# A hybrid decoder layer: the transpose of x in blocks 0 to 2 moved from TensorE to VectorE and DMA

## The edit

In blocks 0 to 2 x is turned in two steps. VectorE transposes each 128x512 tile in blocks of 32x32 into a new tile `xt` (stage `turn`). When the four tiles of a group are turned, SyncE issues 16 transfers from SBUF to SBUF, in two batches of eight, that put the blocks at their partitions in `xp` (`turn_out`). `xp` lies where `xdd_lo` lies. Scaling (`xdd_scale`), high parts and low parts (`xdd_parts`) then run on quarters of a group's channels, which come in another order than before; adding to the state puts them back. These stages and the state product stand units later in the list. B, and all of block 3, are turned on TensorE as before. In the diff "..." marks what is left out.

```diff
 STRIP = 32
+TURNS = T // STRIP
+BLOCKS_IN = P // STRIP
...
         order += due.get((i, "silu"), []) + due.get((i, "group state"), []) + due.get((i, "tr"), [])
+        order += due.get((i, "turn"), [])
         if slot[0] == "project":
             _, b, g, t = slot
             order.append(("conv", b, g, t))
             due[i + 1, "silu"] = [("silu", b, g, t)]
-            due[i + 2, "tr"] = [("cb", g) if t == "C" else ("tr", b, g, t)]
-            if b < LAST:
-                due[i + 2, "parts"] = [("bt_parts", b, g) if t == "B" else ("xdd_parts", b, g, t)]
+            if b == LAST or t == "B":
+                due[i + 2, "tr"] = [("cb", g) if t == "C" else ("tr", b, g, t)]
+            if b < LAST and t == "B":
+                due.setdefault((i + 2, "parts"), []).append(("bt_parts", b, g))
+            elif b < LAST:
+                if (b, g) == (0, 0) or t == GT - 1:
+                    due.setdefault((i + 1, "turn"), []).append(("turn", b, g, t))
+                elif t == GT - 2:
+                    due[i + 2, "turn"] = [("turn", b, g, t)]
+                else:
+                    due.setdefault((i + 3 - t, "parts"), []).append(("turn", b, g, t))
                 if t == GT - 1:
-                    due[i + 4, "group state"] = [("state_mm", b, g, t), ("state", b, g)]
+                    for a in range(BLOCKS_IN):
+                        due.setdefault((i + 6 + a // 2, "turn_out"), []).append(("turn_out", b, g, a))
+                    for n, some in ((3, (0,)), (4, (1, 2)), (5, (3,))):
+                        if (b, g) == (LAST - 1, GROUPS - 1) and n == 5:
+                            n = 4
+                        due.setdefault((i + n, "parts"), []).extend(
+                            [("xdd_scale", b, g, a) for a in some] + [("xdd_parts", b, g, a) for a in some])
+                    if (b, g) == (LAST - 1, GROUPS - 1):
+                        due[i + 5, "group state"] = [("state_mm", b, g, t), ("state", b, g)]
+                    else:
+                        due[i + 6, "group state"] = [("state_mm", b, g, t)]
+                        due.setdefault((i + 7, "parts"), []).append(("state", b, g))
             elif t in X_TILES:
                 due[i + 3, "state"] = [("state_mm", b, g, t)]
                 if t == GT - 1:
                     due[i + 3, "state"].append(("state", b, g))
         elif slot[0] in consumer:
             order.append((consumer[slot[0]],) + slot[1:])
+        order += due.get((i, "turn_out"), [])
         order += due.get((i, "parts"), []) + due.get((i, "state"), []) + after.get(slot, [])
     return order
...
         conv_out = [sb(f"conv_out{s}", [P, T]) for s in range(CONV_SLOTS)]
...
-        bt = [sb(f"bt{s}", [P, T]) for s in range(2)]
+        bt_at = base[0]
+        base[0] += 2 * KB
+        bt = [None, sb("bt1", [P, T])]
...
+        xt = sb("xt", [P, TURNS, GT, STRIP], at=bt_at)
...
-        cbs = [sb(f"cbs{s}", [P, OC, P]) for s in range(2)]
+        base[0] += 2 * KB
...
         xdd_hi = sb("xdd_hi", [P, NC, GC], F32R, at=own_at)
         xdd_lo = sb("xdd_lo", [P, NC, GC], F32R, at=own_at + 8 * KB)
+        xp = sb("xp", [P, NC, GC], at=own_at + 8 * KB)
...
+        cbs = [sb(f"cbs{s}", [P, OC, P], at=late_at + (6 + s) * KB) for s in range(2)]
+        bt[0] = sb("bt_first", [P, T], at=late_at + 11 * KB)
...
+                    b, g, a = args
+                    if a == 0:
+                        sp.wait_ge(turned.sem, turned.at(b, g, GT - 1))
+                        if group_before(b, g, 1):
+                            sp.wait_ge(state_psum.sem, state_psum.at(*group_before(b, g, 1), GT - 1))
+                    src = xt[strip(a)].rearrange("p (c r) t i -> p c r (t i)", r=BLOCKS_IN)
+                    for r in range(BLOCKS_IN):
+                        sp.dma_start(xp[strip(r), :, chunk(a)], src[:, :, r]).then_inc(turn_in[a].sem, 16)
...
                         if before >= 0 and CONVS[before][2] != "C":
-                            act.wait_ge(tr_psum.sem, tr_psum.at(*CONVS[before]))
+                            done = tr_psum if CONVS[before][0] == LAST or CONVS[before][2] == "B" else turned
+                            act.wait_ge(done.sem, done.at(*CONVS[before]))
...
                 elif kind == "xdd_parts":
-                    b, g, t = args
-                    act.wait_ge(xdd_full.sem, xdd_full.at(b, g, t))
-                    if t == 0 and group_before(b, g, 1):
+                    b, g, a = args
+                    act.wait_ge(xdd_scaled.sem, xdd_scaled.at(b, g, a))
+                    if a == 0 and group_before(b, g, 1):
                         act.wait_ge(state_psum.sem, state_psum.at(*group_before(b, g, 1), GT - 1))
-                    act.activation(xdd_hi[:, :, chunk(t)], by_chunk(xdd[X_TRS.index(args) % 2]), ACT.Copy)\
+                    act.activation(xdd_hi[:, :, chunk(a)], xp[:, :, chunk(a)], ACT.Copy)\
                         .then_inc(xdd_hi_done.sem, 1)
...
                     b, g, t = args
                     act.wait_ge(tr_psum.sem, tr_psum.at(b, g, t))
+                    if g == 1:
+                        for arrived in turn_in:
+                            act.wait_ge(arrived.sem, arrived.at(LAST - 1, GROUPS - 1))
...
-                        done = xdd_lo_done if X_TRS[n - 2][0] < LAST else state_psum
-                        dve.wait_ge(done.sem, done.at(*X_TRS[n - 2]))
-                    nw = NC - 1 if b == LAST else NC
-                    if b == LAST:
-                        if g and t == 0:
-                            dve.wait_ge(y_diag_psum.sem, y_diag_psum.at(g - 1, OC - 1))
-                        cols = chunk(t)
-                        for c in range(OC):
-                            ps = src[:, PC + c]
-                            dve.tensor_tensor(heads(xdt[:, c, cols]), ps, per_head(tok_dt[:, c, hh], HD), ALU.mult)
-                            dve.tensor_tensor(heads(xsk[:, c, cols]), ps, per_head(dskip[:, hh], HD), ALU.mult)
+                        dve.wait_ge(state_psum.sem, state_psum.at(*X_TRS[n - 2]))
+                    nw = NC - 1
+                    if g and t == 0:
+                        dve.wait_ge(y_diag_psum.sem, y_diag_psum.at(g - 1, OC - 1))
+                    cols = chunk(t)
+                    for c in range(OC):
+                        ps = src[:, PC + c]
+                        dve.tensor_tensor(heads(xdt[:, c, cols]), ps, per_head(tok_dt[:, c, hh], HD), ALU.mult)
+                        dve.tensor_tensor(heads(xsk[:, c, cols]), ps, per_head(dskip[:, hh], HD), ALU.mult)
                     weight = w_tok[b % 2][:, 0:nw, hh].unsqueeze(3).to_broadcast([P, nw, HT, HD])
                     dve.tensor_tensor(dst[:, 0:nw], src[:, 0:nw], weight, ALU.mult).then_inc(xdd_full.sem, 1)
...
+                elif kind == "turn":
+                    b, g, t = args
+                    dve.wait_ge(silu_done.sem, silu_done.at(b, g, t))
+                    if t == 0 and group_before(b, g, 1):
+                        for arrived in turn_in:
+                            dve.wait_ge(arrived.sem, arrived.at(*group_before(b, g, 1)))
+                    dve.transpose(xt[:, :, t], conv_dst(b, g, t)[:].rearrange("p (n i) -> p n i", i=STRIP))\
+                        .then_inc(turned.sem, 1)
+                elif kind == "xdd_scale":
+                    b, g, a = args
+                    part = by_turn(xp[:, :, chunk(a)])
+                    of = w_tok[b % 2][:, :, g * HG:(g + 1) * HG].rearrange("p c (t h) -> p c t h", h=HT)
+                    weight = of[:, :, :, a * STRIP // HD].unsqueeze(3).to_broadcast([P, NC, GT, STRIP])
+                    dve.wait_ge(turn_in[a].sem, turn_in[a].at(b, g))
+                    dve.tensor_tensor(part, part, weight, ALU.mult).then_inc(xdd_scaled.sem, 1)
                 elif kind == "bt_parts":
                     b, g = args
                     dve.wait_ge(bt_hi_done.sem, bt_hi_done.at(b, g))
                     dve.tensor_tensor(bt_lo[g % 2][:], bank[BANK["tr", b, g, "B"]][:], bt_hi[g % 2][:].bitcast(F32),
                                       ALU.subtract).then_inc(bt_lo_done.sem, 1)
                 elif kind == "xdd_parts":
-                    b, g, t = args
-                    dve.wait_ge(xdd_hi_done.sem, xdd_hi_done.at(b, g, t))
-                    dve.tensor_tensor(xdd_lo[:, :, chunk(t)], by_chunk(xdd[X_TRS.index(args) % 2]),
-                                      xdd_hi[:, :, chunk(t)].bitcast(F32), ALU.subtract).then_inc(xdd_lo_done.sem, 1)
+                    b, g, a = args
+                    dve.wait_ge(xdd_hi_done.sem, xdd_hi_done.at(b, g, a))
+                    dve.tensor_tensor(xdd_lo[:, :, chunk(a)], xp[:, :, chunk(a)],
+                                      xdd_hi[:, :, chunk(a)].bitcast(F32), ALU.subtract).then_inc(xdd_lo_done.sem, 1)
...
+                    into, add = st, add[:]
+                    if b < LAST:
+                        into = st.rearrange("p (t a i) -> p a t i", a=BLOCKS_IN, i=STRIP)
```

(25 more changed lines are left out.)

## What the kernel has to compute

```python
proj = rms_norm(x, norm_g) @ w_in          # x: (2048, 1024)
z, xbc, dt_raw, u, z_pool, g_a, g_b = jnp.split(proj, split_idx, axis=-1)
xbc = jax.nn.silu(causal_depthwise_conv(xbc, conv_w, conv_b))
x_ssm, b_ssm, c_ssm = jnp.split(xbc, [D_INNER, D_INNER + SSM_GROUPS * D_STATE], axis=-1)
dt = jax.nn.softplus(dt_raw + dt_bias)
# per chunk of 128 tokens; 4 groups of 8 heads, head size 64, state size 128
xdt = x * dtc[..., None]
decay_to_end = jnp.exp(a_cs[:, :, -1:] - a_cs)
states = jnp.einsum("bclgn,bclgep->bcgepn", bc, xdt * decay_to_end[..., None])
h = h * chunk_decay + states               # scan over the chunks
y = y_diag + einsum(c, h_before) * exp(a_cs)
```

## The kernel as it stood

| | before |
|---|---|
| time, median of 3 runs | 869.84 us (869.36 to 884.01) |
| time of the profiled execution | 867.9 us |
| its span, slowest core | 866.1 us |
| TensorE matmul busy | 842.0 us, 97% |
| VectorE busy | 622.9 us, 72% |
| ScalarE busy | 508.9 us, 59% |
| GpSimd busy | 295.0 us, 34% |
| TensorE in the chain that ended last | 82% |
| DMA, all queues | 157.19 MB in 50898 packets |

### One profiled run, no edit

One profiled execution on the slowest core, in us unless ns is written; L12 is line 12 of the kernel. 1 busy time (PEld: TensorE's weight loads), 2 busy tenths in 40 slices (PEclk: granted clock), 3 DMA queues, 4 the chain that ended last, 5 costly groups with the idle time before them and its releaser, 6 DMA issues.

```text
span 866.1 us, 13720 instructions; the slowest of 8 cores (862.3 to 866.1 us)
## 1 busy us (share of the span) xinstructions
PE 842.0 (97%) x5122; PEld 721.0 (83%) x5122; DVE 622.9 (72%) x1118; ACT 508.9 (59%) x754; POOL 295.0 (34%) x350
## 2 busy tenths in 40 slices
PE   5999999999999999999999999999999999999996
PEld 4778878888887888887887889888898989999884
DVE  4868998656977756987759748847964847756565
ACT  6586665775655776656655565646365535455464
POOL 2737881000320000220136418824960896000001
PEclk9999999999999999999999999999999999999999
DMA  8776557777555787554573763682465345675652
GB/s 271 225 235 182 159 164 227 222 250 208 156 147 161 199 284 186 159 161 137 143 203 110 220 179 100 174 286 88 129 220 177 120 147 170 180 250 191 192 172 73
DMA packets 50898, 157.19 MB, mean 181 GB/s; under 512 B 4848, under 2 KB 13456, under 8 KB 50832
## 3 DMA queue, kind: packets, MB, share of 16 engines
q1 hardware_dynamic: 48480, 148.94, 57.5%
q10 hardware_dynamic: 2352, 7.37, 2.7%
HBM read 144.72 MB, written 11.57 MB: 180 GB/s over the span
## 4 chain that ended last, share of the span: by engine, by line
PE 82%; DVE 8%; ACT 4%; issue 2%; DMA 2%; SPq 0%; ACTq 0%; DVEq 0%
PE bank L1423 25%; PE bank L1425 24%; PE bank L1424 24%; PE bank L1588 3%; DVE conv_out L1182 2%; DMA w_again<-in_units 1%; DMA xin<-in_x 1%; DVE m L1252 1%; PE bank L1622 1%; PE bank L1651 1%; PE bank L1535 1%; PE bank L1640 1%; ACT conv_out L889 1%; ACT L895 1%; ACT cbuf L888 1%
## 5 line engine op out<-in xcount | busy, mean ns | idle before, releaser
L1423 PE MATMUL bank<-h_hi,w_hi 128*128 128x512 f32 (+2 forms) x920 | 336.1, 365 | 2.2 <-ACT zps L960 1.8
L1425 PE MATMUL bank<-h_hi,w_lo 128*128 128x512 f32 (+2 forms) x920 | 329.5, 358 | 0.0
L1424 PE MATMUL bank<-h_lo,w_hi 128*128 128x512 f32 (+2 forms) x920 | 328.7, 357 | 0.0
L753 POOL TENSOR_TENSOR w_lo<-w_raw,w_hi 128x256 fp32r<-128x256 f32 x288 | 247.4, 892 | 205.0 <-ACT w_hi L799 204.9
L1423 PEld LDWEIGHTS bank<-h_hi,w_hi 128*128 128x128 f32 x920 | 174.3, 190 | 28.3 <-ACT zps L960 2.0
L1425 PEld LDWEIGHTS bank<-h_hi,w_lo 128*128 128x128 f32 x920 | 174.2, 189 | 25.7
L1424 PEld LDWEIGHTS bank<-h_lo,w_hi 128*128 128x128 f32 x920 | 174.6, 190 | 22.6
L1182 DVE SCALAR_TENSOR_TENSOR conv_out<-cbuf,par,conv_out 128x512 f32<-128x512 f32 x160 | 128.5, 803 | 69.6 <-ACT conv_out L889 64.2
L799 ACT ACTIVATE w_hi<-w_raw 128x1024 fp32r<-128x1024 f32 x114 | 119.8, 1056 | 63.6 <-DMA w_raw<-in_units 59.4
L762 POOL TENSOR_TENSOR h_lo<-xch,h_hi 128x256 fp32r<-128x256 f32 x48 | 42.2, 899 | 236.4 <-ACT h_hi L834 236.4
L895 ACT ACTIVATE conv_out<-conv_out,par 128x512 f32<-128x512 f32 x80 | 57.7, 722 | 91.1 <-DVE conv_out L1186 90.8
(11 more groups left out here) (236 smaller groups left out, 1247.1 us busy)
## 6 DMA issues: line engine op xcount, KB each, us to landing
w_raw<-in_units SPq DMA_DIRECT2D x114, 512.0 KB, 3.7
w_again<-in_units SPq DMA_DIRECT2D x60, 512.0 KB, 4.9
w_lo<-lo_scratch SPq DMA_DIRECT2D x60, 512.0 KB, 6.1
lo_scratch<-w_lo SPq DMA_DIRECT2D x20, 512.0 KB, 6.0
xch<-in_x_channels SPq DMA_DIRECT2D x12, 512.0 KB, 7.7
xrows<-in_x ACTq DMA_DIRECT2D x12, 512.0 KB, 7.6
m<-acs_scratch SPq DMA_DIRECT2D x8, 512.0 KB, 9.8
xin<-in_x SPq DMA_DIRECT2D x4, 512.0 KB, 7.6
```

Source lines behind the costliest of these rows:

```text
L753: last = pool.tensor_tensor(w_lo[s][:, part], w_raw[s][:, part], w_hi[s][:, part].bitcast(F32), ALU.subtract)
L1423: pe.matmul(dst, lh, rh, start=start, stop=False)
L1424: pe.matmul(dst, lh, rl, start=False, stop=False)
L1425: return pe.matmul(dst, ll, rh, start=False, stop=stop)
```

## A guess before measuring

TensorE was taken to set the time in blocks 0 to 2, busy 380.42 of 382 us. 869.8 - 21.1 (transposes) + 3 (VectorE) + 4 (transfers) + 1 (state product) = 856.7 us; predicted 856 us, range 846 to 873.

## On the chip

The kernel now needs 10.1% more time.

| | before | after |
|---|---|---|
| time, median | 869.6 us | 956.49 us |
| span of the profiled execution | 866.1 us | 954.5 us |
| TensorE matmul, busy and number | 842.0 us, x5122 | 856.1 us, x4930 |
| VectorE busy | 622.9 us | 637.4 us |
| DMA packets, MB | 50898, 157.19 | 78546, 169.77 |

The change made the kernel slower: 1.1007 times the time of before, 95% interval 1.0978 to 1.1037, or 87 us more. TensorE has 192 matmuls fewer (the transposes of x) and still ends later.

The account below looks back on a forecast made before the run.

Parts of the forecast that it names:

- The strongest way to the other side: Later two blocks' loading stretches: transfers fill the DMA engines, each of 12 groups waits about 2.5 us, time 879 us.
- scaling and low parts stay the same in number: Blocks 0 to 2, VectorE: the count of scalings and low parts is unchanged; no time was charged for them.
- The one wait on VectorE that it priced, at 3 us: Block 0: VectorE, already 31.43 of 32 us busy, lets the convolution fall behind; ScalarE's copies, then TensorE wait, 3 us.
- The gain: Blocks 0 to 2, TensorE: 48 groups of four transposes of x removed at 0.44 us each, 21.1 us.
- the state product was called covered except at the end of block 2: State product six units after the last tile covers both transfer batches, the second narrowly; five units at block 2's end.
- The 1 us for the end of block 2: End of block 2: the state product comes five units after the last tile, most exposed to late transfers, 1 us.
- The terms charged for the transfers (4 us): Weight loads land later in the shared queue and issuing holds its engine; the ring hides most, 4 us charged.
- The estimate of 0.65 us for a transpose: VectorE, blocks 0 to 2: 48 transposes of 128x512, at the time of same-size scaling, an estimated 31 us.
- the 9.8 us of a load from DRAM: Transfers of turned x: nearest row, a finely cut 512 KB load, lands in 9.8 us; each batch is that size.

## Afterwards

### Why the prediction was wrong

The forecast was 856 us, slightly faster than the 869.8 us of before; the measured time was 956.5 us, 87 us slower. The strongest way to the other side that it named, DMA engines full of turned x, was not the way it went: in two stretches compared the DMA share is 0.58 and 0.70, against 0.57 and 0.81 before.

**The main cause is the place of one VectorE instruction in its queue.** The change puts the scaling of x behind the convolution of its slot (the stretch of SCHEDULE that belongs to one unit), where it had stood ahead of it. ScalarE, whose high part needs the scaled x, waits 3.13 us for it in the middle of its slot, and the copies for the next convolution stand behind that wait. ScalarE and VectorE then work one after the other: 7.4 to 8.0 us from convolution to convolution, against TensorE's 5.5 us a unit, in the three slots of a group that hold such parts. With only the scaling put back ahead of the convolution the kernel took 899.7 us, 57 us less. With only the scaling put behind it in the kernel before, that kernel took 917 us, 48 us more, at 6.91 us a slot. It is the largest single part of what was lost.

**The step that failed** was "scaling and low parts stay the same in number". They do, but the sum put nothing for their new place in the queues: it read "the same number" as "the same cost". The one wait on VectorE that it priced, at 3 us, was the convolution falling behind because VectorE is too busy (77% to 85%). What the runs showed in its place is the order in which two queues hand work to each other, 57 us. VectorE was not too busy: from 80 to 112 us it worked 23.77 of 32 us after the change and 31.43 before.

**The gain was sized rightly but not received.** The four transposes of a tile were priced at 0.44 us of TensorE, 21.1 us in all. With the scaling ahead and more distance to the product, the time from one state product to the next in block 1 was 30.5 to 31.6 us where nothing else lay between, against 32.3 to 33.0 before, so the 1.8 us a group is there when nothing waits. In the change as it is, 869.8 - 21.1 = 848.7 us stand against 956.5 us, so 108 us were lost.

**A second step failed: the state product was called covered except at the end of block 2.** With the scaling ahead TensorE still waited 37.9 us for low parts at 11 of the 12 products. The product stands one slot behind the last low part, where it had stood two behind, and in one group of each block a chain of small VectorE instructions for the step sizes dt (8.7 us in a row) falls between a group's transfers and its product: the time to that product was still 39.4 us against 34.9. Putting the product two slots behind, with the transfers one slot later too, brought the kernel from 899.7 to 882.8 us, 17 us less. The 1 us for the end of block 2 was too small also: TensorE waits 7.6 to 11.0 us there in that kernel (two cores).

**The terms charged for the transfers (4 us) and for VectorE's work (3 us)** were not what went wrong. With 4 transfers a group in place of 16 the changed kernel took 954.1 us, 2 us less; with the scaling ahead as well, the slowest of its cores above a granted clock of 0.97 ended about 4 us earlier than without. With the scaling ahead and, from the second group on, the transposes cut to a sixteenth of their columns the time stayed at 900.7 us. The estimate of 0.65 us for a transpose nearly held (0.687 us); it was a mean over two tile sizes, and the scaling of a 128x512 tile alone takes 0.687 us in the kernel before. The Trainium skill says in "Vector Engine (DVE) Microarchitecture Reference", section 3.8, that the 32x32 transpose is pipelined to one element per cycle per lane. The trace agrees as far as it goes: in the changed kernel the transpose takes as long as the multiply of a tile of that size (0.683 us). A transfer from SBUF to SBUF of 64 KB in runs of 512 B landed in 2.5 us, where the prediction had gone by the 9.8 us of a load from DRAM eight times as large. The Trainium skill says in "DMA: Bandwidth & Descriptors", section "Why small descriptors are slow (HBM only)", that transfers from SBUF to SBUF do not suffer the penalty of small descriptors. No run here shows that by itself, since the two transfers differ in size and in where they start.

**The clock made it worse.** After TensorE has stood for 5.5 us, the first matmuls of the state product start 0.43 us apart in place of 0.23, the lower of the two clock levels (1.2 GHz against 2.4), and the granted clock of a stretch of 32 us with such waits is 0.84. In blocks 0 to 2 of the changed kernel (slowest core) 141 starts are that far apart, and 3 in the kernel before: 138 x 0.20 = 28 us. TensorE's waits, added up over the whole execution, are 89.6 us after and 15.4 us before, 74 us more. Together that is 102 of the 108 us. The 57 us of the order include their share of the clock: with the scaling put back ahead 55 such starts were left.

**What stays open.** With both repairs the kernel takes 882.8 us, 34 us above 848.7 and still 13 us slower than before the change. On one core of it the trace has TensorE waiting 12.7 us for the low parts of the normalized x (`h_lo`) ahead of the dt product, 9.9 us for low parts of x and 4.3 us for ScalarE's copies. These were only read and not tested. The low parts `h_lo` are ready 1.7 to 5.1 us later in it than in the kernel before (core 4 of both); why was not tried.

### What to carry to other kernels

When work moves between engines that each run a queue in order, draw the ring before adding up busy times: who waits for whom within a slot, and what stands behind that wait. A producer should stand ahead of long work on its engine when its consumer stands in the middle of the consumer's slot; here that place was worth 57 us and the work moved only 21. Look also at the longest uninterrupted chain that can fall between the last producer and TensorE's product: here it was 8.7 us, and one more slot of distance, with the stages ahead of it moved along, was worth 17 us.

### What the runs showed that I had not expected

- With the scaling ahead, removing most of VectorE's added work changed nothing (900.7 against 899.7 us), although one stretch of block 0 had VectorE busy 31.43 of 32 us before.
- A slack of two slots in place of one in front of a product, with the transfers moved along, is worth 17 us, more than was seen of the transfers (2 to 4 us) and the transposes on VectorE (none) together.
- SyncE takes 5.1 us to issue a batch of eight transfers (0.6 us each, against 0.33 to 0.43 us for a weight load), and this cost little: with four transfers a group in place of sixteen the kernel was 2 to 4 us faster.
